# A two-layer backbone step: normalised convolution moved beside the last projections, and layer 1 re-ordered with pairs of transposes, two buffers of gated rows and the halo tile among the output projections

## The edit

Layer 0:

- Attention gate `GB`: ScalarE computes SiLU from the bank straight into the gate buffer; VectorE's multiply is gone, and `GB` now comes ahead of `V`. The factor 0.5 in `T1` becomes 1.
- The 28 `LT` pieces move from stage B into stage A2, beside the projections of groups 3 and 4, the last two behind the very last `QB`. Each is now one SiLU on ScalarE and one VectorE product. `LW` come three to a step, the conv pieces two to every three steps.
- The ring of projection banks has six banks; the returned keys and values share four buffers in place of two and two.
- Mask and bias become one table on the host (masked places hold -10000), so `ET` is a transfer and an exponential that writes the table directly; the mask's transfer is gone.
- The halving of the taps moves on VectorE into group 1, its store on GpSimd behind the loads of the second weights.
- Stage B starts with attention and `ET` alone; three tiles of `OP` come in the context tiles, the 12 `MB` lie wider apart, and `CL` comes behind the first half tile of the last output projections, so behind `XR` of tile 24.

Layer 1:

- The four transposes of a group come in two pairs with one tile of `CO` between them (groups 2 to 5).
- `Z1` has two buffers.
- The halo tile's `CU` and the last `CD` are laid among the `CO` of the group before the last.

The core of the diff:

```diff
@@ order_a2
-        work = [[("V", s, jj)] for jj in range(len(tiles))] + [[("GB", s, c)] for c in range(4)] + [[("SV", s), ("QM", s, 0)]]
+        work = [[("GB", s, c)] for c in range(4)] + [[("V", s, jj)] for jj in range(len(tiles))] + [[("SV", s), ("QM", s, 0)]]
+        first_qm = len(work) - 1
...
-            if (i > 1 or (i == 1 and w >= 9)) and g < NGRP and w % 5 in (0, 2, 4):
+            if (i > 1 or (i == 1 and w >= 9)) and g < NGRP and w % 3 != 2:
...
-                out += ln[:2]
-                ln = ln[2:]
+                n = lts = 0
+                while ln and n < 4:
+                    if ln[0][0] == "LT" and (w >= first_qm or lts == 2):
+                        break
+                    if ln[0][0] == "LR" and w <= first_qm:
+                        break
+                    if ln[0][0] == "LW" and n == 3:
+                        break
+                    lts += ln[0][0] == "LT"
+                    n += 1
+                    out.append(ln.pop(0))
@@ order_b
-    out = spread(att_steps(0, 8), lt_steps((0, 1)) + ets + lt_steps((2, 3)))
-    out += spread(att_steps(8, 12), lt_steps((4, 5, 6)) + out_steps(0, 6))
-    out += spread(att_steps(12, 16), after_tiles(out_steps(6, 11), mods, 2))
+    out = spread(att_steps(0, 8), [[]] * 4 + ets + out_steps(0, 3))
+    out += spread(att_steps(8, 12), after_tiles(out_steps(3, 10), mods[:14], 1))
+    out += spread(att_steps(12, 16), after_tiles(out_steps(10, 14), mods[14:], 2))
...
@@ order_c
-        out += trans(s + 1)
-        if s > 0:
-            for jj in range(4):
-                out += [("CO", s - 1, jj, 0), ("CO", s - 1, jj, 1), ("CS", s - 1, jj)]
+        if s == 0:
+            out += trans(1)
+        elif s < last:
+            t = trans(s + 1)
+            out += t[0:2] + outs(s - 1, 0) + t[2:4] + outs(s - 1, 1) + outs(s - 1, 2) + outs(s - 1, 3)
+        else:
+            out += trans(NSUP) + outs(s - 1, 0) + [("CU", NSUP, 0, 0), ("CU", NSUP, 0, 1)] + outs(s - 1, 1)
+            out += win(s, 0, 4) + outs(s - 1, 2) + win(s, 4, 8) + outs(s - 1, 3)
+    for jj in range(4):
+        out += outs(last, jj)
@@ buffers
-    bank_a = ring("bank_a", PSF[0:5])
+    bank_a = ring("bank_a", PSF[0:6])
@@ ScalarE, LT
+                act.activation(out=TMP[nta % 4][:, :N], in_=bank_v.tile("LT", grp, c)[:, :N], func=AF.Silu, scale=SM[:, LG + c:LG + c + 1],
+                               bias=SM[:, LB + c:LB + c + 1]).then_inc(*sn_done.up(grp, c))
@@ ScalarE, ET
-                act.activation(out=EB[h % 2][:], in_=EB[h % 2][:], func=AF.Exp).then_inc(*eb_exp.up(h))
+                act.activation(out=ET[:, h, :, :].rearrange("p a b -> p (a b)"), in_=EB[h % 2], func=AF.Exp).then_inc(*et_done.up(h))
@@ GpSimd, start
-        pool.wait_ge(*cwh_done.of("CWH"))
-        pool.dma_start(out=sW, in_=CWB).then_inc(*cw_out.landed("CW"))
         pool.wait_ge(*mod0_mm.of("mod0"))
         for g in range(4):
             pool.dma_start(out=W0B[:, :, g * 512:(g + 1) * 512], in_=w0v[:, :, 1536 + g * 512:2048 + g * 512]).then_inc(*w0b_in.landed(g))
+        pool.wait_ge(*cwh_done.of("CWH"))
+        pool.dma_start(out=sW, in_=CWB).then_inc(*cw_out.landed("CW"))
```

More of the change, by code:

```diff
@@ L120, in order_a2 @@
     g = m = 0
-    ln = sum(norm_steps(), [])
+    ln = norm_work()
     for i, s in enumerate(A2):
@@ L226, in conv_cols, with norm_work @@
     return 1024 + 98 * w0, [(12 + w0 + i, 98 * i, 98) for i in range(min(5, 21 - w0))]
[L229 to L234, removed]
+def norm_work():
+    work = [("LW", w) for w in range(33)] + [("LR",)]
+    done = 0
+    for g in range(7):
+        last = conv_cols(g)[1][-1][0]
+        work += [("LX", w) for w in range(done, last + 1)] + [("LT", g, c) for c in range(4)]
+        done = last + 1
+    return work
 def after_tiles(steps, extra, each):
@@ L290, in trans, with outs, win @@
         return [("CT", s, p) for p in range(4)] if s <= NSUP else []
+    def outs(s, jj):
+        return [("CO", s, jj, 0), ("CO", s, jj, 1), ("CS", s, jj)]
+    def win(s, c0, c1):
+        return [("CD", s, cc) for cc in range(c0, c1)]
+    last = NSUP - 1
     out = trans(0)
-    for s in range(NSUP + 1):
-        nx = norm(s + 1)
-        for jj in range(len(SUPC[s][1])):
+    for s in range(NSUP):
+        nx = norm(s + 1) if s < last else []
+        for jj in range(4):
             out += [("CU", s, jj, 0), ("CU", s, jj, 1)] + nx[jj:jj + 1]
@@ L299, in order_c @@
                 out.append(("CD", s - 1, cc))
-            if s < NSUP:
-                out.append(("CG", s, cc))
-        out += trans(s + 1)
-        if s > 0:
-            for jj in range(4):
-                out += [("CO", s - 1, jj, 0), ("CO", s - 1, jj, 1), ("CS", s - 1, jj)]
+            out.append(("CG", s, cc))
+            if s == last and cc == 3:
+                out += norm(NSUP)
+        if s == 0:
[6 more added lines that the diff above has]
+            out += win(s, 0, 4) + outs(s - 1, 2) + win(s, 4, 8) + outs(s - 1, 3)
+    for jj in range(4):
+        out += outs(last, jj)
     return out
@@ L417, in build_program @@
     SQ = [sb(ea, f"SQ{i}", [512], BF16) for i in range(2)]
-    K32 = [sb(ea, f"K32{i}", [512]) for i in range(2)]
-    V32 = [sb(ea, f"V32{i}", [512]) for i in range(2)]
+    KV32 = [sb(ea, f"KV32{i}", [512]) for i in range(4)]
     QKT = [sb(ea, f"QKT{i}", [4, 4, 128], BF16) for i in range(3)]
@@ L436, in build_program @@
     TNB = sb(eb, "TNB", [1024])
-    TN = [TNB[:, i * 512:(i + 1) * 512] for i in range(2)]
     PW = TNB[:].bitcast(BF16).rearrange("p (k n) -> p k n", k=8)
-    SN = [sb(eb, f"SN{i}", [512], BF16) for i in range(2)]
+    sb(eb, "GAPS", [512])
     PT = [sb(eb, f"PT{i}", [2, 9, 128], BF16) for i in range(3)]
@@ L893, in pe_program @@
                 continue
+            if kind == "LT":
+                _, grp, c = lab
+                col, parts = conv_cols(grp)
+                if c == 0:
+                    if grp == 0:
+                        pe.wait_ge(*fl_in.of("FL"))
+                    pe.wait_ge(*lx_done.of(parts[-1][0]))
+                if free := bank_v.vacant():
+                    pe.wait_ge(*free)
+                ps = bank_v.take("LT", grp, c)
+                for w, c0, n in parts:
+                    mm = pe.matmul(ps[:, c0:c0 + n], lhsT=UW[:, w, c * 128:(c + 1) * 128], rhs=FLIP[:, 0:n], start=True, stop=True)
+                mm.then_inc(*lt_mm.up(grp, c))
+                continue
             if kind not in ("U", "GA", "V", "GB", "QM", "QB", "KT"):
@@ L906, in pe_program @@
                 pe.wait_ge(*w0_in[2].of(2))
-            if kind == "V" and lab[2] == 0:
+            if kind == "GB" and lab[2] == 0:
                 if POS[s] == 0:
@@ L1680, in _att_tables @@
         bias[:, pi] = rpb[:, dr, dc]
-    eb = np.ascontiguousarray(bias.transpose(2, 0, 1, 3)).reshape(128, 8 * 13 * 128)
-    em = np.ascontiguousarray(mask.transpose(1, 0, 2)).reshape(128, 13 * 128)
-    return eb, em
+    bias = np.where(mask[None] > 0, bias, np.float32(-1e4))
+    return np.ascontiguousarray(bias.transpose(2, 0, 1, 3)).reshape(128, 8 * 13 * 128)
 def _band_tables2(flip):
```

175 lines of the change are left out of this document (71 added, 104 removed).

## The computation

```python
# layer 0
h = rms_norm(x, g0) * (1 + scale) + shift
a, b, ga, q, k, v, gb = split(h @ w_in_0)              # 3 x 512 and 4 x 512 columns
u = a * sigmoid(b)
y = layer_norm(depthwise_conv(u, width=31) + conv_b, ln_g, ln_b)
z_conv = silu(y) * silu(ga)
p = softmax(q k^T / 8 + bias inside the window, context keys too)   # 8 heads of 64
z_att = (p @ v) * silu(gb)
x = x + gate * (concat(z_conv, z_att) @ w_out_0)
# layer 1
h = rms_norm(x, g1) * (1 + scale) + shift
u, g = split(h @ w_in_1)
d = window_mean(u, 2 / 4 / 8 / 16 by channel group) - u
x = x + gate * (((d @ pool_w) * pool_scale * silu(g)) @ w_out_1)
```

## Baseline

| what | value |
|---|---|
| median of 3 runs | 1249.59 us (1249.18 to 1255.85) |
| the profiled execution | 1252.03 us |
| its span on core 6, the slowest | 1250.5 us (the others 1228.0 to 1249.1) |
| TensorE busy | 989.1 us, 79% of the span |
| VectorE busy | 585.2 us, 47% |
| ScalarE busy | 564.8 us, 45% |
| TensorE's share of the chain that ended last | 59% |

### Profiler output for the unedited kernel

How to read it: one execution, slowest core, us unless ns; L and a number is a source line. 1 busy time by engine, 2 the same in 40 slices (tenths; PEclk the granted TensorE clock), 3 DMA queues, 4 the chain that set the end, 5 groups by cost and what they waited for, 6 DMA issues and landing times.

```text
span 1250.5 us, 22583 instructions; the slowest of 8 cores (1228.0 to 1250.5 us)
## 1 busy us (share of the span) xinstructions
PE 989.1 (79%) x8048; PEld 518.2 (41%) x8048; DVE 585.2 (47%) x1003; ACT 564.8 (45%) x865; POOL 104.4 (8%) x164
## 2 busy tenths in 40 slices
PE   0089999789887887841368888889939998999996
PEld 0044444445444443321244455445424444444443
DVE  1033353234454585363696645556621244353455
ACT  2056664453333336453566665777634314214110
POOL 3010000101010110011001120110000000000000
PEclk9999999999999999965558989999969999999998
DMA  9999750977665371159516696983393030311212
GB/s 179 143 197 232 194 173 22 256 231 232 185 190 158 69 196 61 56 118 183 183 37 135 176 186 150 222 209 111 111 265 114 1 135 18 118 68 68 84 52 84
DMA packets 97978, 175.22 MB, mean 140 GB/s; under 512 B 19464, under 2 KB 65688, under 8 KB 96464
## 3 DMA queue, kind: packets, MB, share of 16 engines
q0 software_dynamic: 56528, 82.35, 30.0%
q1 hardware_dynamic: 41344, 91.45, 24.8%
HBM read 152.89 MB, written 52.46 MB: 164 GB/s over the span
## 4 chain that ended last, share of the span: by engine, by line
PE 59%; DMA 10%; DVE 9%; ACT 9%; issue 7%; another core or an unknown queue 4%; DVEq 0%; POOL 0%; SPq 0%; ACTq 0%; POOLq 0%
PE psd L939 11%; PE psd L930 10%; PE psd L1103 7%; PE psd L1133 7%; PE psb L1054 6%; PE psd L1092 4%; PE psd L1006 4%; PE psd L1025 3%; DMA XY<-xs 2%; DMA XY<-ebias 2%; DVE QKT L1433 2%; ACT TMP L1217 2%; ACT TMP L1220 2%; DVE TNB L1502 2%
## 5 line engine op out<-in xcount | busy, mean ns | idle before, releaser
L1277 ACT ACTIVATE PT<-psd 128x768 bf16<-128x768 f32 (+1 forms) x236 | 174.0, 773 | 85.0 <-PE psd L1006 82.4
L930 PE MATMUL psd<-HT,W0B 128*128 128x512 bf16 (+2 forms) x672 | 145.4, 366 | 7.9 <-DVE QKT L1433 7.9
L1092 PE MATMUL psd<-REG,ZGA 128*128 128x512 bf16 x400 | 90.7, 389 | 2.7 <-DVE ZGA L1601 2.7
L930 PEld LDWEIGHTS psd<-HT,W0B 128*128 128x128 bf16 x672 | 62.4, 99 | 72.5 <-issue 13.0
L939 PE MATMUL psd<-WAR,HT 128*128 128x512 bf16 x400 | 90.0, 387 | 1.8 <-DVE HT L1381 1.2
L1103 PE MATMUL psd<-ZGA,REG 128*128 128x512 bf16 x384 | 90.8, 383 | 0.0
L1133 PE MATMUL psd<-WO,ZGA 128*128 128x512 bf16 x384 | 85.5, 384 | 3.2 <-DVE ZGA L1621 3.2
L1433 DVE SCALAR_TENSOR_TENSOR QKT<-psd,PRM,TMP 128x512 bf16<-128x512 f32 (+2 forms) x56 | 39.9, 712 | 94.4 <-ACT TMP L1220 94.2
L1006 PE MATMUL psd<-WAR 64*128 64x128 bf16 x792 | 57.8, 243 | 33.2 <-ACT PT L1277 27.6
L939 PE MATMUL psd<-W0B,HT 128*128 128x512 bf16 x280 | 74.0, 422 | 11.6 <-DVE QKT L1433 11.6
L1549 DVE TENSOR_TENSOR PT<-PT,ET 128x1280 bf16<-128x1280 bf16 (+1 forms) x68 | 54.9, 807 | 57.4 <-ACT PT L1277 57.4
(11 more groups left out here) (156 smaller groups left out, 1555.1 us busy)
## 6 DMA issues: line engine op xcount, KB each, us to landing
WAR<-sW SPq DMA_DIRECT2D x34, 480.0 KB, 5.1
sY<-XY POOLq DMA_DIRECT2D x25, 512.0 KB, 4.0
REG<-xs SPq DMA_DIRECT2D x19, 512.0 KB, 8.3
XY<-xs SPq DMA_DIRECT2D x17, 512.0 KB, 5.8
YR<-sY SPq DMA_DIRECT2D x16, 512.0 KB, 5.9
XY<-ebias POOLq DMA_DIRECT2D x8, 832.0 KB, 8.1
REG<-w_ada POOLq DMA_DIRECT2D x12, 512.0 KB, 9.9
ys<-YR POOLq DMA_DIRECT2D x12, 512.0 KB, 2.9
```

What stands on the lines that cost most here:

```text
L930: mm = pe.matmul(ps[:, :N], lhsT=w[:, k, col:col + 128], rhs=hT[:, k, :N], start=(k == 0), stop=(k == 7))
L1092: mm = pe.matmul(ps[:, :], lhsT=H1[s % 2][:, k, jj * 128:(jj + 1) * 128], rhs=WUT[:, 4 * n:4 * n + 4, k * 128:(k + 1) * 128], start=(k == ...
L1277: act.activation(out=pt[:, :, 3 * gi:3 * gi + k, :].rearrange("p h a b -> p h (a b)"), in_=bank_s.tile(*lab)[:, :, :k * 128], func=AF.Exp) ...
```

## Measured

Run time went down by 5.4%.

The changed kernel ran in 1184.8 us (median of 4 runs, 1180.5 to 1191.3) against 1252.5 us of the kernel before (4 runs). The ratio is 0.946, with a 95% interval of 0.941 to 0.952, so it is 5.4% faster, by 67.7 us. A second set of runs gave 1182.0 against 1252.9 us, 0.943 (0.941 to 0.945). In some executions, whatever the kernel, half of the cores or all show a lower granted clock (0.80 against 0.93 in one of the seven of the second set, 1289 us long), and the ratios here leave these slow executions out, while the medians in us behind "Measured" hold them. Forecast were 1163 us and a range of 1134 to 1202: the time lies in the range, 22 us above the forecast, and the gain was 68 of 87 us.

The account below looks back on a forecast made before the run. In A2 TensorE waits for the chain behind it, in early B everything for VectorE and ScalarE, in C the order is left. Terms -9 -18 -52 +3 -11 = -87 on 1252.0 us give 1165, stated as 1163; range 1134 to 1202.

Parts of the forecast that it names:

- start: Up to the first `U`: rows normalised once loaded, first weights then the last wait; -9 us, 0 to -16.
- A2: Layer 0 projections: sixth bank and gate without VectorE's multiply save waits, added `LT` cost some; -18 us, -5 to -32.
- B: Attention and output projections: `LT` gone, tables earlier, better clock, early `OP` tiles; -52 us, -26 to -65.
- into C: Entry to layer 1: `CL` stands later and nothing covers it; +3 us, 0 to +8.
- C: Layer 1: fewer transpose waits, second buffer, halo tile's `CU`, clock; -11 us, -7 to -13.
- the case with nothing lost: At the start: the earlier row loads take nothing from the first weights, so first `U` at 52 us, 16 gained.
- the 100.3 of the working: Groups 0 and 1 of A2: 40 projections, 16 `QB` and 28 `CV` at unit prices, 100.3 us without waits.
- Rival (1): A2 gives nothing: VectorE and ScalarE wait in turn, later `LT` push the end; 1181 us, chance 0.12.
- The table loads: Border of A2 and B: two more ScalarE table loads, 1.28 us each by the profile row, without drain; 2.6 us.
- its -3: Early B, up to the first latent tile: last `ET` 7 to 8 us earlier, 89.4 to 86 us.
- the 1.7 of the clock: End of stage C: TensorE never idle ahead of the last projections, so the clock stays up; 1.7 us, an estimate.
- The rival of the other side: Stage B: without `LT`, TensorE is never busy enough for full clock; +153 us, 1316 us, chance 0.04.

Follow-up runs that it names:

- the run again: The changed kernel run once more without edits, as base for the other runs of its chip: 1182.0 us, 0.943 of the kernel before.
- before, six banks: The kernel before with one edit, a sixth bank in the ring of projection banks: 1223.8 us, 0.978 of the kernel before.
- five banks: The changed kernel with five projection banks again, all else kept: 1214.3 us, 0.971 of the kernel before.
- `OP` as before: The changed kernel with stage B's output projections and `MB` laid as before, `LT` staying in A2: 1181.5 us, 0.944 of the kernel before.
- the old order: The changed kernel with stage C in the order of the kernel before, two buffers of gated rows kept: 1193.4 us, 0.954 of the kernel before.

## Review

### Why the prediction came out as it did

By the steps of its sum, on the profiled execution (forecast, measured): start -9, -6.4; A2 -18, -11.2; B -52, -48.8; into C +3, +12.4; C -11, -8.4; A1, which had no term, +0.9. Sum -87 and -61.5. In the run again, whose profiled execution was not the longest of its set, they are -5.8, -17.7, -52.3, +11.0, -12.4 and +3.6, in all -73.6: there the entry's 8 us and the 7 of start and A1 are what is missing, and the rest is at or a little over the forecast.

**The start** was right in mechanism and 3 us off in size. The 2 MB of rows took 11 us from the weights (45.0 to 56.0), not 8, and with them held back `U` began at 52.9, the 52 of the case with nothing lost. By the Trainium skill's "DMA: Bandwidth & Descriptors" (section "Queues, rings and completion order") two queues with work share the engines. The trace agrees as far as the sharing goes, by these 11 us.

**A2**, by groups (us, borders to about 1 us):

| kernel | 6, 5 | 0, 1 | 2, 3 | 4 | A2 |
|---|---|---|---|---|---|
| before | 64.0 | 118.0 | 99.8 | 42.0 | 323.8 |
| forecast | 58 | 102 | 96 | 50 | 306 |
| changed | 56.3 | 107.8 | 96.1 | 52.4 | 312.6 |
| changed, run again | 57.1 | 100.1 | 94.7 | 54.2 | 306.1 |
| before, six banks | 54.6 | 107.7 | 101.4 | 37.3 | 301.0 |
| five banks | 63.4 | 108.9 | 108.7 | 55.5 | 336.4 |

In the run again all but group 4 are within 2 us of the forecast, and groups 0 and 1 take the 100.3 of the working. In the profile after they have a wait of 5.8 us for the convolution's weights at 271.5 more, which was in no term. It is not in every execution: six of the eleven other profiles of the changed kernel and its versions have none, the other five 2.6 to 6.3 us; why stays open. The prediction had VectorE busy nine tenths in groups 2 and 3. It was so where the statistics stand, 31.15 of 34.9 us, and 0.67 over the two groups:

```profile
380.40:415.30 34.90, 25.31 (x124) 11.10 (x122) 31.15 (x79) 9.32 (x15) 4.55 (x6) 0.85 0.38 61
```

What the prediction did not have is that the bank by itself is worth more than the whole term: 323.8 to 301.0 in the kernel before, and 27 us of the time. The other edits of A2 together cost it 5 to 12 us, of which 8.7 are `LT`'s matmuls; measured against the bank alone they gain 7 us each in groups 0 and 1 and in 2 and 3, and cost 17 in group 4 (37.3 to 54.2 us), where half of the `LT` stand. So that the sum of A2 agrees in the run again is in part luck: for group 4 the prediction had no gain of the bank, 4.7 us, and half of what the other edits cost, 8 against 17. Rival (1), that the later `LT` push the end, shows in group 4, and was held off by the bank. The table loads cost what the row said: at the border the load at 519.00 took 1.28 us, and the next activation began at 520.29. The Trainium skill's "ScalarE: Activation LUTs" (section "What ACT_TABLE_LOAD costs") puts a drain of 1.38 us behind a load. It does not show here as time in which ScalarE was held.

**B** was right in its sum, -52 against -48.8, and wrong in one of the reasons. The three early tiles are worth nothing (B 324.0 us, 323.1 with `OP` as before), since they stand behind the wait and not in it. Without them early B would have been 70.8 us; they took 16.8 of that back and shortened late B by 15.9, for which the prediction had nothing and 9. Two errors cancel, and that early B came out at its -3 is luck. All the rest, 372.9 to 323.1 us, is there with `OP` as before: `LT` gone and the tables shorter, which no run took apart. The last table was complete 8.7 us nearer to the start of B (7 to 8 forecast), though through shorter waits at the later tables, as the wait for the third grew by 8 us. The clock was 0.89 in the first 15 us of the latent tiles and 0.99 over all of late B. The waits for the modulation weights are gone.

**Into C** is the step that failed, and the largest part of the missing 26 us, 9 of them. The prediction had "two `OP` parts of 1 us each and a load behind", +3 and at most +8; it was +12.4. Measured against the last `OP`, the four loads were issued 2.9 us ahead of it instead of 8.1, which is 5 us, and they landed in a median of 21.4 us where those of before (the first line) had 9.5:

```profile
WAR<-sY SPq DMA_DIRECT2D x4, 512.0 KB, 9.5
...
WAR<-sY SPq DMA_DIRECT2D x4, 512.0 KB, 21.4
```

The rest, 7 us, is thus contention: issued later, the loads have the second group's rows and 3 MB of band table and weights beside them from their start, where before they had a head start of 4 us. The prediction counted the place and put the contention at nothing. Either remedy, an earlier place or the others held, took about 15 us out of the stage, more than the 12.4 that the change had added.

**C** was right: -8.4 in the profile, -12.4 in the run again, and 14 us by the ratio of the old order. The transposes gave 5.8 us (9.9 to 4.1) where 5.2 were forecast, and the 3.2 of the last `CO` came as well. So did the 1.7 of the clock: the last 64 matmuls of `CO` took 15.66 us before and 13.98 now.

```profile
1227.24 15.66 PE L1133 MATMUL psd<-WO,ZGA 128*128 128x512 bf16 x64 [3.24 <-DVE ZGA L1621]
...
1167.29 13.98 PE L1154 MATMUL psd<-WO,Z1B 128*128 128x512 bf16 x64
```

What is missing in the profile after are the window sums' waits on `U`, 3.1 us longer there and 0.6 shorter in the run again. The 3.2 were put down to the second buffer, though; with it and the old order the wait was still 2.9.

The rival of the other side, TensorE at half clock through B, does not show: over late B the clock was 0.99, and 0.94 with `OP` as before.

### What to carry to other kernels

Where a wait for a free result bank repeats at every step, try one more bank by itself before moving work: here it alone made the kernel before 27 us faster, where the whole change gave some 70, and work moved into the same stage used part of it up. When a load is moved later, look at what is issued beside it, on all queues: here it paid to let the loads that the next stage waits for start alone. And work meant to fill a wait has to stand in the order ahead of what ends the wait; laid behind it, it filled nothing here and delayed what came next.

### What had not been expected of the hardware

Four loads of 512 KB each landed in a median of 8.3 us when the other loads waited for them, in 6.6 us when 3 MB of band table and weights were issued 4 us behind them, and in 20.4 to 21.4 us when these and four more such loads were issued within some 7 us. In early B 0.93 and 0.91 of the transfer engines' time was taken in the two orders of the loads, and 13 us won at one wait came back as 19 us at another.
